# Position bias summed with the selection mask on GpSimd, and the maximum over logits taken by VectorE in two passes

**Profiler page.** One profiled execution on the slowest core, in us unless ns is written; L12 is line 12 of the kernel. 1 busy time (PEld: TensorE's weight loads), 2 busy tenths in 40 slices (PEclk: granted clock), 3 DMA queues, 4 the chain that ended last, 5 costly groups with the idle time before them and its releaser, 6 DMA issues.

```text
span 810.0 us, 20222 instructions
## 1 busy us (share of the span) xinstructions
PE 764.4 (94%) x7577; PEld 705.1 (87%) x7577; DVE 584.5 (72%) x1151; ACT 420.7 (52%) x1259; POOL 396.5 (49%) x576
## 2 busy tenths in 40 slices
PE   3999899999999999999999799979899998999998
PEld 3889879799999999999999699857688878898998
DVE  3644867999988988989999957787956467555121
ACT  6755575333665786576555646555545454422120
POOL 3453533535945594579297536249561427410220
PEclk9999999999999999999999899999999999999999
DMA  8212021211002312221203235594653634442632
GB/s 279 92 29 78 20 80 37 72 54 53 27 29 79 93 47 73 80 93 47 73 28 95 103 118 169 150 263 125 155 179 120 206 115 142 125 136 60 214 104 85
DMA packets 69766, 83.55 MB, mean 103 GB/s; under 512 B 20299, under 2 KB 55803, under 8 KB 69419
## 3 DMA queue, kind: packets, MB, share of 16 engines
q1 hardware_dynamic: 64986, 68.68, 27.2%
q0 software_dynamic: 4688, 13.64, 6.0%
HBM read 64.95 MB, written 17.34 MB: 102 GB/s over the span
## 4 chain that ended last, share of the span: by engine, by line
PE 49%; DVE 21%; issue 18%; ACT 7%; POOL 4%; DMA 1%; DVEq 1%; SPq 0%; ACTq 0%; POOLq 0%
PE psum L1315 11%; PE psum L2260 8%; PE psum L2263 8%; DVE flag L2018 4%; PE psum L1246 4%; PE psum L1264 3%; PE psum L2188 3%; DVE bit_kept L2032 3%; POOL w_low L543 2%; PE psum L1225 2%; PE psum L1231 1%; DVE scores L1988 1%; PE psum L1229 1%; DVE flag_count L943 1%; PE psum L2124 1%
## 5 line engine op out<-in xcount | busy, mean ns | idle before, releaser
L2263 PE MATMUL psum<-w_high,xT_high 128*128 128x256 f32 x640 | 184.1, 288 | 6.0 <-ACT stage L1794 5.9
L2018 DVE TENSOR_SCALAR_CACHE_REDUCE flag<-scores,candidate 128x384 f16<-128x384 f32 (+2 forms) x192 | 181.7, 946 | 6.9
L2263 PE MATMUL psum<-w_low,xT_high 128*128 128x256 f32 x640 | 180.6, 282 | 0.0
L2263 PE MATMUL psum<-w_high,xT_low 128*128 128x256 f32 x640 | 180.5, 282 | 0.0
L543 POOL TENSOR_TENSOR w_low<-w_raw,w_high 128x256 fp32r<-128x256 f32 (+1 forms) x144 | 109.5, 796 | 65.9 <-ACT w_high L1676 56.0
L2263 PEld LDWEIGHTS psum<-w_high,xT_high 128*128 128x128 f32 x640 | 121.5, 190 | 8.3 <-ACT stage L1794 6.1
L2263 PEld LDWEIGHTS psum<-w_high,xT_low 128*128 128x128 f32 x640 | 121.5, 190 | 0.4
L2263 PEld LDWEIGHTS psum<-w_low,xT_high 128*128 128x128 f32 x640 | 121.6, 190 | 0.0
L2260 PE MATMUL psum<-xT_high,w_high 128*128 128x384 f32 (+3 forms) x312 | 103.3, 331 | 0.9 <-POOL w_low L543 0.9
L2260 PE MATMUL psum<-xT_low,w_high 128*128 128x384 f32 (+3 forms) x312 | 100.1, 321 | 0.0
L2260 PE MATMUL psum<-xT_high,w_low 128*128 128x384 f32 (+3 forms) x312 | 100.1, 321 | 0.0
(11 more groups left out here) (329 smaller groups left out, 1830.7 us busy)
## 6 DMA issues: line engine op xcount, KB each, us to landing
w_raw<-in_w_main SPq DMA_DIRECT2D x40, 512.0 KB, 4.3
x_rows<-in_x_prompt SPq DMA_DIRECT2D x8, 512.0 KB, 6.6
page_keys<-in_cache_kt SPq DMA_DIRECT2D x32, 128.0 KB, 3.4
page_keys<-in_cache_kt POOLq DMA_DIRECT2D x32, 128.0 KB, 4.0
page_values<-in_cache_v SPq DMA_DIRECT2D x32, 128.0 KB, 3.4
page_values<-in_cache_v POOLq DMA_DIRECT2D x32, 128.0 KB, 3.7
x_res<-in_x_prompt SPq DMA_DIRECT2D x32, 128.0 KB
out<-y_rows SPq DMA_DIRECT2D x32, 128.0 KB
```

The source lines that it names most:

```text
L2018: dve.tensor_scalar(JK[:, 0:w], sc, threshold(k), None, op, ALU.add, accum_out=CNT[:, k:k + 1]).then_inc(s["dve_chain"], 1)
L2263: last = pe.matmul(ps(BANK[n], w, rows(i)), x[:, k, row0(i):row0(i) + rows(i)], ww[:, sl, k, 0:w], start=first, stop=final)
```

**Starting point.**

| what | value |
|---|---|
| median of 3 runs | 808.8 us |
| the profiled execution's own time, its span | 811.72 us, 810.0 us |
| mean granted TensorE clock | 0.989 |
| busy: PE, DVE, ACT, POOL | 94%, 72%, 52%, 49% |
| start of the first maximum (L1164), start of the last | 532.9 us, 732.5 us |
| POOL, one 128x256 subtraction (L543), mean of 144 | 796 ns |
| DVE, maximum over 128x640 (L1164), mean of 8 | 833 ns |

**Reference program.**

```python
def t5_bucket(n):                      # 32 buckets; all distances from 128 on share the last one
    ...

def sparse_attn(q, k_sel, v_sel, idx, q_pos, valid, rel_table):
    ...
    logits = jnp.einsum('btngd,btknd->btngk', qg, k_sel).astype(F32) * HEAD_DIM ** -0.5
    bias = rel_table.astype(F32)[t5_bucket(q_pos[None, :, None] - idx)]
    bias = bias.reshape(B, T, K, A_KV_HEADS, A_GROUP).transpose(0, 1, 3, 4, 2)
    logits = jnp.where(valid[:, :, None, None, :], logits + bias, -jnp.inf)
    p = jax.nn.softmax(logits, axis=-1)
    out = jnp.einsum('btngk,btknd->btngd', p.astype(v_sel.dtype), v_sel)
```

**Patch.** The bias table goes out to DRAM 128 times instead of once, and comes back already turned, so that no antidiagonal matrix is needed. GpSimd adds the mask's near part (the last 256 keys) and a head's bias into one of eight slots, up to eight heads ahead of the maximum; its calls stand between GpSimd's other work. VectorE takes the maximum over the far keys with the mask, then over the near keys with the sum, beginning with the first pass's result. The products of the bias and the two instructions that split it into high and low parts are gone.

```diff
-                sp.dma_start(BRAW[:, :, :], bass.AP(d_ut, 0, [[1, P], [UL, AH], [1, NEAR]])).then_inc(s["bias_in"], 16)
+                sp.dma_start(BIAS[:, :, :], bass.AP(d_ut, P - 1, [[AH * UL - 1, P], [UL, AH], [1, NEAR]])).then_inc(s["bias_in"], 16)
...
-            sp.dma_start(d_ut.ap(), UT[0:AH, :]).then_inc(s["bias_table_out"], 16)
+            sp.dma_start(bass.AP(d_ut, 0, [[UL, AH], [AH * UL, P], [1, UL]]), rep(UT[0:AH, :], P)).then_inc(s["bias_table_out"], 16)
...
+            def mask_bias(end):
+
+                while made[0] < end:
+                    m = made[0]
+                    t, h = tile(m), m % AH
+                    near = min(t + 1, 2) * P
+                    ge(gp, s["max_ready"], m - AH + 1)
+                    mask = MSK[:, SC0[t] + (t - 1) * P:SC0[t] + (t + 1) * P] if t >= 2 else TRI[:, 2 * P - near:2 * P]
+                    gp.tensor_tensor(MB[:, h, NEAR - near:NEAR], mask, BIAS[:, h, NEAR - near:NEAR], ALU.add)\
+                        .then_inc(s["mask_bias_ready"], 1)
+                    made[0] += 1
...
+            gp.wait_ge(s["bias_in"], 16)
+            gp.wait_ge(s["masks_ready"], 6)
+            gp.wait_ge(s["intra_products_ready"], NT * NG)
+            mask_bias(AH)
             load_key_pages(gp, numbers, 3)
...
-            for n in (11, 13, 15):
-                load_key_pages(gp, numbers, n)
+            mask_bias(16)
+            load_key_pages(gp, numbers, 11)
+            load_key_pages(gp, numbers, 13)
+            mask_bias(19)
+            load_key_pages(gp, numbers, 15)
+            mask_bias(24)
             gp.wait_ge(s["chunk_output_copied"], NT * NG)
...
             for x in range(NT + 1):
+                mask_bias(MIX_ROWS_AT[x] + 5 if x < NT else NA)
                 gain(x)
                 gated(x)
                 if x == 2:
+                    mask_bias(45)
                     split_w(gp, NU)
                 if x == 5:
+                    mask_bias(53)
                     split_w(gp, NU + 1)
...
-        def act_bias(act):
-            act.wait_ge(s["bias_in"], 16)
-            act.wait_ge(s["intra_products_ready"], NT * NG)
-            act.activation(BH[:, :, :], BRAW[:, :, :], ACT.Copy).then_inc(s["bias_high_ready"], 1)
...
-                if i == NT - 3:
-                    dve.wait_ge(s["bias_high_ready"], 1)
-                    dve.tensor_tensor(BL[:, :, :], BRAW[:, :, :], f(BH[:, :, :]), ALU.subtract).then_inc(s["bias_low_ready"], 1)
...
-                    lg = ps(2 * (m % 2), P * (t + 1))
-                    mask = MSK[:, SC0[t]:SC0[t] + P * (t + 1)] if t >= 2 else TRI[:, (1 - t) * P:2 * P]
-                    dve.tensor_tensor_reduce(lg, lg, mask, -HD ** -0.5, 3e38, ALU.add, ALU.min, accum_out=NB[:, h:h + 1])\
-                        .then_inc(s["max_ready"], 1)
+                    far, near = max(t - 1, 0) * P, min(t + 1, 2) * P
+                    first = 3e38
+                    if far:
+                        ge(dve, s["max_ready"], m - 1)
+                        lg = ps(2 * (m % 2), far)
+                        link(dve.tensor_tensor_reduce(lg, lg, MSK[:, SC0[t]:SC0[t] + far], -HD ** -0.5, 3e38, ALU.add, ALU.min,
+                                                      accum_out=FARM[:, m % 2:m % 2 + 1]))
+                        first = FARM[:, m % 2:m % 2 + 1]
+                    dve.wait_ge(s["mask_bias_ready"], m + 1)
+                    lg = ps(2 * (m % 2), near, o=far)
+                    dve.tensor_tensor_reduce(lg, lg, MB[:, h, NEAR - near:NEAR], -HD ** -0.5, first, ALU.add, ALU.min,
+                                             accum_out=NB[:, h:h + 1]).then_inc(s["max_ready"], 1)
...
-                    pe.wait_ge(s["bias_low_ready"], 1)
-                    pe.wait_ge(s["masks_ready"], 6)
...
-                    k0, k1 = max(c0, (t - 1) * P), min(c0 + n, (t + 1) * P)
-                    if k0 < k1:
-                        for half in (BH, BL):
-                            pe.matmul(ps(bank, k1 - k0, o=k0), ANR[:, :],
-                                      half[:, h, k0 - (t - 1) * P:k1 - (t - 1) * P], start=False, stop=False)
```

More of the change, by code:

```diff
@@ L35 @@
 NEAR = 2 * P
-CONSTS_IN = 14 * 16
+CONSTS_IN = 13 * 16
 UL = 383
@@ L145 @@
 NUMBERS_AT = (UNITS.index(("hv", 0)), UNITS.index(("hv", 1)))
-BIAS_AT = JOB0[LAST] + 12
 QUERIES_AT = JOB0[LAST] + 15
@@ L222, in hymba_step @@
         IDN = sb("ident", [P])
-        ANR = sb("antidiagonal_r", [P], F32R)
         QG = sb("q_gain", [HD])
@@ L265, in hymba_step @@
         NB = sb("neg_max", [8])
+        FARM = sb("neg_max_far", [2])
         RS = sb("row_sum", [2, 8])
@@ L351, in hymba_step @@
         assert _e <= cur[0]
-        TRF, ANT, _ = over(cur[0], ("causal_add_f", [P], F32), ("antidiagonal", [P], F32))
+        TRF, _ = over(cur[0], ("causal_add_f", [P], F32))
         VN, PN, DG, _e = over(cur[0] - 2048, ("v_new", [UW], F32), ("prob_new", [BR], F32), ("diag", [BR], F32))
@@ L371, in hymba_step @@
         RSM, _e = over(H0, ("relu_sample", [PAST + 1], F32))
-        BRAW, = over(R0_, ("bias_raw", [AH, NEAR], F32))[:1]
-        BL, = over(R0_, ("bias_low", [AH, NEAR], F32R))[:1]
-        VT, BH, PT0, PT1, _e = over(H0, ("values_T", [NT, UW], F32), ("bias_high", [AH, NEAR], F32R),
+        BIAS, = over(R0_, ("bias", [AH, NEAR], F32))[:1]
+        VT, MB, PT0, PT1, _e = over(H0, ("values_T", [NT, UW], F32), ("mask_bias", [AH, NEAR], F32),
                                     ("pT_0", [NT, P], F32), ("pT_1", [NT, P], F32))
@@ L393, in hymba_step @@
         d_hv = nc.dram_tensor("hv_spill", [2, SB, NG, HD], F32)
-        d_ut = nc.dram_tensor("bias_spill", [AH, UL], F32)
+        d_ut = nc.dram_tensor("bias_spill", [P, AH, UL], F32)
         d_ao = nc.dram_tensor("attn_sample_spill", [SB, 512], F32).ap()
@@ L733, in sp_tail @@
                 if y == SOUTS[0]:
-                    sp.wait_ge(s["scores_ready"], NA)
+                    sp.wait_ge(s["max_ready"], NA)
                     sp.wait_ge(s["attn_values_done"], NA // 2)
@@ L770, in sample_state @@
                 link(last)
+                mask_bias(11)
                 for b in range(SB):
@@ L775, in sample_state @@
                 last.then_inc(s["sample_state_ready"], 1)
+                mask_bias(14)
                 gp.wait_ge(s["sample_state_ready"], 1)
@@ L784, in sample_state @@
                     gp.wait_ge(s["sample_hq_padded"], hh + 1)
+            made = [0]
+            def mask_bias(end):
[8 more added lines that the diff above has]
+                    made[0] += 1
             def gain(x):
@@ L826, in gp_tail @@
             gp.tensor_scalar(HOSM[0:BR, :], HOSM[0:BR, :], MN[0:BR, 1:2], 0.0, ALU.mult, ALU.add).then_inc(s["sample_hgrn_normed"], 1)
-            for n in (3, 5, 7):
-                load_value_pages(gp, numbers, n)
+            load_value_pages(gp, numbers, 3)
+            mask_bias(VALUES_AT[1] + 6)
+            load_value_pages(gp, numbers, 5)
+            mask_bias(VALUES_AT[3] + 6)
+            load_value_pages(gp, numbers, 7)
             for x in range(NT + 1):
+                mask_bias(MIX_ROWS_AT[x] + 5 if x < NT else NA)
                 gain(x)
@@ L1446, in _ @@
                              (INM[:, :, :], c_masks[:, 0:256]),
-                             (HM[0:BR, :], c_masks[0:BR, 656:674]), (TRF[:, :], c_masks[:, 400:528]), (ANT[:, :], c_masks[:, 528:656])):
+                             (HM[0:BR, :], c_masks[0:BR, 656:674]), (TRF[:, :], c_masks[:, 400:528])):
                 sp.dma_start(dst, src).then_inc(s["const_in"], 16)
@@ L1581, in _ @@
             gp.wait_ge(s["const_in"], CONSTS_IN)
-            gp.tensor_scalar(ANR[:, :], ANT[:, :], 1.0, 0.0, ALU.mult, ALU.add)
             gp.tensor_scalar(E8B[0:8, :], E8[0:8, :], 1.0, 0.0, ALU.mult, ALU.add)
@@ L1891, in _ @@
                         chunk(*event)
-                    if n == BIAS_AT:
-                        act_bias(act)
                     if n in BUILD_AT:
```

**Outcome.** Slower: a run takes 2.7% more time than it did.

The changed kernel took a median of 832.82 us in 10 runs (824.71 to 840.01), the kernel before 808.97 us in 10 runs beside it: a ratio of 1.027, 95% interval 1.0223 to 1.0316. It is 24 us slower. The profiled execution took 833.41 us, with a span of 831.7 us and a mean granted TensorE clock of 0.975. Repeated runs of one kernel differ by up to 15 us here, those of the kernel before too (803 to 817 us in 25 runs), so a difference of a few microseconds between two profiled executions is called that and no more.

What follows compares the result with a forecast made beforehand. It took TensorE as nearly full in the attention's middle, with VectorE's chain counting in the first eight heads. 4 us from the build plus about 9 us of products, less 3 to 4, gave some 9 us net: 800 us, between 791 and 811.

Steps and rivals of the forecast that it cites:

- 15 us of products, 9 us of gain: Attention: removing 144 bias products frees about 15 us of TensorE time, of which about 9 us count as gained.
- A busy share of 0.96 in one stretch: Attention's middle stretch: TensorE busy 28.7 of 30 us, against only 36.7 of 41 us in the first stretch.
- 4 us from the bias split: Ahead of the attention: ScalarE's rounding, 1.92 us, and VectorE's remainder, 2.29 us, vanish; first head starts about 4 us earlier.
- The second pass, 17 us on VectorE and 3 to 4 on the chain: Attention maximum: about 0.35 us for each of 48 heads, 17 us of VectorE in all, 3 to 4 us paid back.
- The rival in the prediction: GpSimd's in-order sums hold loads, gates or VectorE, half a microsecond a head over 48 heads: about 820 us; no separate chance.

**Why the prediction was wrong.**

**The main cause: a write that the prediction passed over.** The changed kernel is 24 us slower (832.82 against 808.97 us), mainly because it writes the bias table to DRAM 128 times instead of once, 1,532 KB, at 62.6 us. For 30 us this holds the DMA engines at a busy share of 0.46, and in that time GpSimd fetches index keys, each fetch waiting for the last. Two fetches that waited 1.9 us each in the kernel before waited 15.9 and 13.7 us. GpSimd's next weight split came 24.6 us later, TensorE stopped for 9.4 us waiting for it, and the first of VectorE's 31 rounds of key selection moved from 147.3 to 161.6 us. VectorE is busy some nine tenths of the time from there to the end of the selection, so the delay is carried through. The write put alone into the kernel before took it from 807.54 to 825.64 us (ratio 1.0254, interval 1.0194 to 1.0313). The changed kernel with the table written once, and read back with its rows in reverse order, took 812.76 us, which cannot be told from the kernel before (ratio 1.0029, interval 0.9992 to 1.0067).

The prediction spoke of what lies ahead of the attention only as 4 us saved; the step that failed is that a changed transfer, hundreds of microseconds ahead, was given no price at all. Its size alone would not have sufficed as a price. At 62.6 us, beside a chain of short fetches, the write delays the selection's end by 13.7 us in the kernel before and by 17.2 us in the changed one. Issued at 180.7 us the same bytes delayed no fetch, and the selection ended at 443.6 us, as with the table written once (444.3 us). That kernel still took 819.0 us, 1% more than the kernel before, for reasons that stay open.

Half of each delayed fetch's packets moved at once and half some 11 to 14 us later, so the write held a part of the engines and not all. The Trainium skill, page "DMA: Bandwidth & Descriptors", section "Rules for kernel authors", says that a transfer's slowest dimension, if shorter than 16, limits how many of the 16 engines it uses. The write's slowest dimension is the 8 heads, and both the busy share of 0.46, which is 7.4 engines of 16, and the half of each fetch that waited agree with eight. The trace does not name the engine of a packet, and a write spread over all engines was not tried.

**A further hold in the selection.** The scan at the selection's end came 20.1 us later, 6 us more than the first round. VectorE's small instruction that marks the bits to keep was held for 7.8 us by a run of GpSimd's tensor instructions three times in the changed kernel and twice in the kernel before. The kernels with the rest of the change all have the third hold, whatever the write, so it is no effect of the write; without the early wide write about half of it is made up by a first round that starts 3 to 4 us earlier than in the kernel before. The prediction had no term for either, and why the two engines' work falls together differently is open.

**15 us of products, 9 us of gain.** The prediction counted 15 us of TensorE time gone, and 9 of them as time. The first number was about right: in a kernel without bias products, sums or second pass, and so without the bias, but with the wide write issued late, TensorE's busy time from the first to the last maximum fell by 13.1 us (186.55 to 173.47). The second was wrong. That kernel took 808.38 us, ratio 1.0001 with an interval down to 0.9964, so at most 3 us are left of the gain in the total. In the profiled executions the heads took 6.6 us less (193.0 against 199.6 us), and TensorE's idle time grew by 7 us; 2.5 us of the 6.6 had been lost at the selection's end. A busy share of 0.96 in one stretch had been read as a bound on that stretch. But the heads are a chain through logits, maximum, exponential, transposes and values, and half of the TensorE time taken away became waiting: for the copies of the transposed probabilities alone it waited 13.6 us instead of 7.4.

**4 us from the bias split.** The prediction took the rounding of the bias on ScalarE, 1.92 us, and its remainder on VectorE, 2.29 us, as saved. Both did leave the chain, but from the selection's last scan to the first maximum the time fell only from 91.5 to 89.2 us, and in four other kernels without the two instructions it was 89.3 to 91.5 us: a gain of 0 to 2.3 us. In the changed kernel the load of the query rows, 3.30 us, stands in the chain.

**The second pass, 17 us on VectorE and 3 to 4 on the chain.** The prediction gave the second pass 17 us of VectorE's time, of which 3 to 4 us would lie on the path. VectorE's busy time grew by 12 us (136.0 to 148.1) from one pass to two passes over the mask alone, both without the bias, and the medians by 3.5 us (808.38 to 811.92, ratios 1.0001 and 1.0046 with intervals that overlap). As far as the runs can tell, what reaches the path was close to the forecast, and VectorE's own price was put too high.

**GpSimd's sums.** The rival in the prediction was that a late sum holds VectorE, or that GpSimd's order holds what lies behind it, at about 820 us. No wait of the maximum for a sum shows in the trace. Still, in profiled executions the 64 heads, from the first maximum to the last, take 203.0 to 204.9 us with the sums and 195.9 us with two passes over the mask alone and no sums. One part of that is seen directly. While six sums run back to back, one VectorE instruction that belongs to the sample rows' softmax stretches from 0.75 to 3.05 us, and the next maximum starts behind it. VectorE in order of time in the changed kernel:

```profile
635.20 3.05 DVE L1177 TENSOR_SCALAR prob_sample<-prob_sample,softmax_sample 64x1025 f32<-64x1025 f32 x1
638.18 0.68 DVE L1187 CUSTOM_DVE_ANT_0 psum<-psum,mask 128x512 f32<-128x512 f32 x1
```

GpSimd in the same stretch:

```profile
633.87 3.83 POOL L796 TENSOR_TENSOR mask_bias<-mask,bias 128x256 f32<-128x256 bf16 x6
```

The instruction in the kernel with two passes and no sums:

```profile
619.67 0.75 DVE L1177 TENSOR_SCALAR prob_sample<-prob_sample,softmax_sample 64x1025 f32<-64x1025 f32 x1
```

In the changed kernel it ends 0.55 us after the sums, at about 638 us, and so makes 2.3 of the 7 to 9 us; where the others go is open. What the sums cost in the total is open too. With the wide write issued late the medians are 819.0 us with the sums and 811.92 without them; with the table written once and the sums it is 812.76, and these runs scatter from 808 to 818 us.

**What to carry to other kernels.**

Price each changed transfer where it is issued, however far that lies from the code the change is about: look for short transfers that run one after another at that moment, because in this kernel each of them waited for a bulk transfer. A busy share near 1 on one engine is no promise that work taken from it shortens the stretch; ask which wait would end last without it. And a profile ahead of the changed place is part of the comparison: the first milestone that differs, here the first selection round at 161.6 instead of 147.3 us, pointed to the cause before any total did. Expect, too, that work moved in time meets another engine's work elsewhere: 6 us of the 20 were such a meeting.

**What the runs showed of the hardware.**

Some of VectorE's instructions that work from SBUF to SBUF lengthen while GpSimd runs tensor instructions. The 64x1025 scaling went from 0.75 to 3.05 us, and a 128x6 instruction from 0.23 to 7.8 us; both ended within 0.6 us of the end of GpSimd's run of instructions. The 128x512 products of the recurrence's output rose from means of 859 and 833 ns to 980 and 1,114 ns, while the kernel without sums kept 858 and 833 ns. The selection's counting pass over 128x1024, from SBUF to SBUF too, took 1.28 us in every kernel. The maximum, with one operand in PSUM, kept its time: its 128x640 pass took 833 ns both times. The Trainium skill, page "SBUF — State Buffer", section "Who interferes with whom", says that the two engines share a pair of SBUF ports, that such scaling can contend for it in modes that use both ports, that VectorE instructions with two SBUF inputs contend with GpSimd instructions that read SBUF, and that outside those modes instructions with at most one SBUF input do not; the scaling, the products and the maximum agree with that.

A transfer that moves 49 to 53 GB/s can keep DMA engines at a share of 0.46: the bytes moved in a stretch say little of how long a small transfer will wait behind others. The write's 1,024 packets of 1,532 bytes took 226 ns each in the median; the eight of the table written once, of the same size, took 65 ns. Why is not shown.
